# Down products of the last hidden group, token half 1: feature-major into z, or token-major tile by tile

## The edit

Half 0 of the last group stays as it is. For half 1 the weights of the group are loaded a second time, as six blocks of 128 hidden features by 1024 output features (wl), into the space of the finished activations, and split by ACT and DVE during half 0. PE turns the old z of tiles 4 to 7 during half 0 (zt_turn), and ACT copies it to the output staging. Then for each of the tiles 4 to 7 and each half of its features PE multiplies with f as the stationary operand and whole rows of wl as the moving one, so that the result lies token-major in PSUM; DVE adds it to the staged old z and sums it in the same operation (tile_add). Tiles 0 to 3 are turned between the first four of these eight. All norms are made on DVE, in the order 0, 1, 4, 2, 3, 5, 6, 7, and tiles 0 to 3 are staged in other buffers than before. The matmuls of 512 columns and the transposes are as many as before.

```diff
...
+        with ExitStack() as inner:
+            wl_lo = inner.enter_context(nc.sbuf_tensor("wl_lo", [P, FG, T], FP32R))
+            wl_hi = inner.enter_context(nc.sbuf_tensor("wl_hi", [P, FG, T], FP32R))
...
+        with over() as t:
+            t("under_tail", [P, 3 * KT + 1, T])
+            tail = t("tail", [P, 3, T])
...
         def staged(t):
-            return act_region[:, t, :]
+            if t >= TT // 2:
+                return act_region[:, 2 * FG + t - TT // 2, :]
+            return tail[:, t, :] if t < 3 else silu_buf[:]
...
+        MEANS = (0, 1, 4, 2, 3, 5, 6, 7)
         g_row, b_row = sq2, sum2
-        ON_POOL = (0, 1, 2, 4)
+        NORMED = (0, 1, 4, 2, 3, 5, 6)
...
-            for q in range(2 * KT):
-                load_down(U_LAST + q, (U_LAST + q) % 2, len(GROUPS) - 1, q % KT)
+            for q in range(KT):
+                load_down(U_LAST + q, (U_LAST + q) % 2, len(GROUPS) - 1, q)
                 if q == 1:
                     sp.dma_start(g_row[:], ln2_g.broadcast_to([P, D])).then_inc(rows_loaded, 16)
                     sp.dma_start(b_row[:], ln2_b.broadcast_to([P, D])).then_inc(rows_loaded, 16)
+                if 2 <= q < 2 + FG // 2:
+                    if q == 2:
+                        sp.wait_ge(unit_done, 2 + U_LAST)
+                    for f in (2 * q - 4, 2 * q - 3):
+                        sp.dma_start(act_region[:, f, :], w_down_v[:, F_AT[-1] + f, :]).then_inc(wl_there(f)[0], 16)
             out_v = out[0].rearrange("(t p) f -> p t f", p=P)
-            def store(t):
-                if t in ON_POOL:
-                    sp.wait_ge(out_pool, ON_POOL.index(t) + 1)
-                else:
-                    sp.wait_ge(out_dve, {3: 1, 5: 2, 6: 3}[t])
+            for n, t in enumerate(NORMED):
+                sp.wait_ge(out_dve, n + 1)
                 sp.dma_start(out_v[:, t, :], staged(t)).then_inc(out_stored, 16)
-            for t in (0, 1, 2, 3, 5, 4, 6):
-                store(t)
             for b in range(2):
-                sp.wait_ge(out_dve, 4 + b)
+                sp.wait_ge(out_dve, TT + b)
                 sp.dma_start(out_v[:, TT - 1, half(b)], staged(TT - 1)[:, half(b)]).then_inc(out_stored, 16)
             sp.wait_ge(out_stored, 16 * (TT + 1))
...
-            pool.wait_ge(rows_loaded, 32)
-            for n, t in enumerate(ON_POOL):
-                pool.wait_ge(out_rstd, t + 1)
-                own.did(g.tensor_scalar(staged(t), staged(t), out_stat(t, NEG_MEAN), out_stat(t, RSTD), ALU.add, ALU.mult))
-                own.did(g.tensor_tensor(staged(t), staged(t), g_row[:], ALU.mult))
-                g.tensor_tensor(staged(t), staged(t), b_row[:], ALU.add).then_inc(out_pool, 1)
...
+            def zt_take(i):
+                act.wait_ge(outT_done, i + 1)
+                A(staged(TT // 2 + i), bank[i % 2][:], ACT.Copy).then_inc(out_copied, 1)
+            def wide_hi(f):
+                act.wait_ge(*wl_there(f))
+                A(wl_hi[:, f, :], act_region[:, f, :], ACT.Copy).then_inc(f_hi_done, 1)
             for d in range(KT):
                 if d + 2 < KT:
-                    hi_at(U_LAST + KT + d + 2)
-                if d == 0:
-                    out_take(0)
-                    out_take(1)
-                if d == 1:
-                    out_square(0)
-                    out_square(1)
-                if d == 2:
-                    out_root(0)
-                    out_root(1)
-                    out_take(2)
-                    out_take(3)
-                if d == 3:
-                    out_square(2)
-                    out_square(3)
-                if d == 4:
-                    out_root(2)
-                    out_root(3)
-            for i in range(TT // 2):
-                out_take_first(i)
-            for t in range(TT // 2, TT):
+                    hi_at(U_LAST + d + 2)
+                if 1 <= d < 1 + FG:
+                    wide_hi(d - 1)
+                if 2 <= d < 2 + TT // 2:
+                    zt_take(d - 2)
+            def out_take(t):
+                act.wait_ge(outT_done, TT // 2 + t + 1)
+                A(staged(t), bank[2 + t % 2][:], ACT.Copy, accum_out=out_stat(t, SUM_1)).then_inc(out_copied, 1)
+            def out_square(t):
+                act.wait_ge(out_mean, MEANS.index(t) + 1)
+                A(squared(t), staged(t), ACT.Square, bias=out_stat(t, NEG_MEAN), accum_out=out_stat(t, RSTD))\
+                    .then_inc(out_sq, 1)
+            def out_root(t):
+                act.wait_ge(out_var, MEANS.index(t) + 1)
+                A(out_stat(t, RSTD), out_stat(t, RSTD), ACT.Sqrt).then_inc(out_rstd, 1)
+            out_take(0)
+            out_take(1)
+            out_square(0)
+            out_square(1)
+            out_square(4)
+            out_root(0)
+            out_root(1)
+            out_root(4)
+            out_take(2)
+            out_take(3)
+            out_square(2)
+            out_square(3)
+            out_root(2)
+            out_root(3)
+            for t in range(5, TT):
                 out_square(t)
-                if t > TT // 2:
-                    out_root(t - 1)
-            out_root(TT - 1)
+                out_root(t)
...
+            def wide_lo(f):
+                dve.wait_ge(f_hi_done, FB + f + 1)
+                v.tensor_tensor(wl_lo[:, f, :], act_region[:, f, :], f32(wl_hi[:, f, :]), ALU.subtract)\
+                    .then_inc(f_lo_done, 1)
+                if d + 2 < KT:
+                    lo_at(U_LAST + d + 2)
+                if 1 <= d < 1 + FG:
+                    wide_lo(d - 1)
+            def tile_add(i, h):
+                t = TT // 2 + i
+                dve.wait_ge(tile_made, 2 * i + h + 1)
+                dve.wait_ge(out_copied, TT // 2)
+                v.tensor_tensor_reduce(out=staged(t)[:, half(h)], in0=bank[i % 2][:, half(h)], in1=staged(t)[:, half(h)],
+                                       op0=ALU.add, op1=ALU.add, scale=1.0, scalar=0.0,
+                                       accum_out=out_stat(t, SUM_1 + h)).then_inc(tile_added, 1)
...
+            tile_add(0, 0)
+            mean_of(0)
+            mean_of(1)
+            tile_add(0, 1)
+            mean_of(4)
+            var_of(0)
+            var_of(1)
+            var_of(4)
+            out_norm(0)
+            tile_add(1, 0)
+            out_norm(1)
+            mean_of(2)
+            mean_of(3)
+            out_norm(4)
+            tile_add(1, 1)
+            var_of(2)
+            var_of(3)
+            mean_of(5)
+            out_norm(2)
+            tile_add(2, 0)
+            var_of(5)
+            out_norm(3)
+            out_norm(5)
+            tile_add(2, 1)
+            mean_of(6)
+            var_of(6)
+            tile_add(3, 0)
+            out_norm(6)
+            tile_add(3, 1)
+            mean_of(7)
+            var_of(7)
...
             A_DONE = 2 + len(GROUPS) * KT
+            def zt_turn(i):
...
+                turn_rows(bank[i % 2], TT // 2 + i, range(KT)).then_inc(outT_done, 1)
...
-            for a in range(2):
-                for d in range(KT):
-                    pe.wait_ge(acc_added, 2 + (len(GROUPS) - 1 + a) * KT + d - 1)
-                    if a + d == 0:
-                        half_pair(U_LAST, (2, 3), 0, f_split, GROUPS[-1], f_hi, f_lo,
-                                  second=lambda: pe.wait_ge(acc_added, 2 + (len(GROUPS) - 1) * KT))
-                    if a or d >= 2:
-                        half_product(U_LAST + a * KT + d, 2 + d % 2, a, None, range(GROUPS[-1]), f_hi, f_lo)
-                    if a and d in (0, 2):
-                        out_turn(d)
-                        out_turn(d + 1)
-                    if a and d == 5:
-                        pe.wait_ge(acc_added, A_DONE + KT // 2)
-                        for i in range(TT // 2):
-                            if i < 2:
-                                pe.wait_ge(out_copied, 3 + i)
-                            turn_rows(bank[i], TT // 2 + i, range(KT // 2)).then_inc(outT_done, 1)
-            pe.wait_ge(acc_added, A_DONE + KT - 1)
-            for i in range(3):
-                turn_rows(bank[i], TT // 2 + i, range(KT // 2, KT - 1))
-            pe.wait_ge(acc_added, A_DONE + KT)
-            for i in range(3):
-                turn_rows(bank[i], TT // 2 + i, range(KT - 1, KT)).then_inc(outT_done, 1)
-            turn_rows(bank[3], TT - 1, range(KT // 2, KT)).then_inc(outT_done, 1)
+                    pe.wait_ge(out_copied, TT // 2 + t - 1)
+                turn_rows(bank[2 + t % 2], t, range(KT)).then_inc(outT_done, 1)
+            def tile_half(i, h):
+                t = TT // 2 + i
+                if i < 2:
+                    pe.wait_ge(out_copied, 3 + i)
+                else:
+                    pe.wait_ge(tile_added, 2 * (i - 2) + h + 1)
+                for f in range(FG):
+                    pe.wait_ge(f_hi_done, FB + f + 1)
+                    pe.wait_ge(f_lo_done, FB + f + 1)
```

(114 more changed lines are left out.)

## The computation

```python
x = layer_norm(ALPHA * x + mix @ w_out, ln1_g, ln1_b)
gu = x @ w_gu                                 # 1024 tokens, 1024 -> 2 * 2816
ffn = (silu(gu[..., :2816]) * gu[..., 2816:]) @ w_down
return layer_norm(ALPHA * x + ffn, ln2_g, ln2_b)   # over the 1024 features of each token
```

## Where the time went without the edit

| | before |
|---|---|
| median of 3, us | 2225.86 |
| profiled execution's own time, us | 2221.97 |
| span of its trace, us | 2220.2 |
| PE busy, share of the span | 2112.3 us, 95% |
| DVE, ACT, POOL busy, us | 1103.3, 748.1, 211.4 |
| PE busy in 2080.00 to 2124.00 (44.00 us) | 44.00 us |
| PE busy in 2124.00 to 2160.00 (36.00 us: gate/up ends, half 0 of the last group) | 34.37 us |
| PE busy in 2160.00 to 2198.50 (38.50 us: half 1) | 38.32 us |
| PE busy in 2198.50 to 2220.20 (21.70 us: behind the last product) | 1.79 us |
| granted PE clock in these four stretches | 1.00, 1.00, 1.00, 0.62 |

### One profiled run, no edit

How to read it: one execution, slowest core, us unless ns; L and a number is a source line. 1 busy time by engine, 2 the same in 40 slices (tenths; PEclk the granted TensorE clock), 3 DMA queues, 4 the chain that set the end, 5 groups by cost and what they waited for, 6 DMA issues and landing times.

```text
span 2220.2 us, 25864 instructions
## 1 busy us (share of the span) xinstructions
PE 2112.3 (95%) x9826; PEld 1693.9 (76%) x9826; DVE 1103.3 (50%) x1712; ACT 748.1 (34%) x1195; POOL 211.4 (10%) x174
## 2 busy tenths in 40 slices
PE   5999999989999999999978998989999999999996
PEld 4888888878888877688855667868788888888875
DVE  7744463663234373877778874473412222221236
ACT  3311124431112444655765654332111111111124
POOL 1000002300000231112200000320000000000005
PEclk6999999999999999999979999999999999999998
DMA  8532333222111422101100002321211111111122
GB/s 297 154 116 91 98 110 86 76 62 71 40 46 48 132 79 86 50 20 38 50 27 1 1 1 105 95 67 53 62 47 43 43 57 47 45 50 52 54 83 106
DMA packets 227500, 154.75 MB, mean 70 GB/s; under 512 B 6597, under 2 KB 215638, under 8 KB 227286
## 3 DMA queue, kind: packets, MB, share of 16 engines
q1 hardware_dynamic: 220800, 134.53, 20.0%
q0 software_dynamic: 4608, 16.78, 2.3%
q10 hardware_dynamic: 2006, 2.31, 0.3%
HBM read 145.21 MB, written 8.39 MB: 69 GB/s over the span
## 4 chain that ended last, share of the span: by engine, by line
PE 81%; DVE 11%; ACT 4%; issue 2%; POOL 1%; DMA 1%; ACTq 0%; DVEq 0%; POOLq 0%; SPq 0%
PE pair L2015 44%; PE pair L2032 17%; PE pair L2251 4%; PE pair L2218 3%; PE pair L2073 3%; PE pair L2352 2%; PE pair L2320 2%; DVE act_region L1662 1%; DVE w_lo L1289 1%; PE pair L2334 1%; PE pair L2239 1%; PE pair L2044 1%; ACT proj L967 1%; ACT w_hi L744 1%; PE pair L2125 1%
## 5 line engine op out<-in xcount | busy, mean ns | idle before, releaser
L1295 DVE TENSOR_TENSOR w_lo<-w_raw,w_hi 128x1024 fp32r<-128x1024 f32 x101 | 123.8, 1226 | 675.0 <-ACT w_hi L751 674.7
L751 ACT ACTIVATE w_hi<-w_raw 128x1024 fp32r<-128x1024 f32 x102 | 108.2, 1061 | 806.3 <-PE pair L2015 767.6
L2015 PE MATMUL pair<-act_hi,w_hi 128*128 128x512 f32 x1168 | 360.3, 390 | 3.8 <-ACT v_all L907 1.8
L2015 PE MATMUL pair<-act_lo,w_hi 128*128 128x512 f32 x1168 | 359.6, 389 | 0.0
L2015 PE MATMUL pair<-act_hi,w_lo 128*128 128x512 f32 x1168 | 359.6, 389 | 0.0
L2015 PEld LDWEIGHTS pair<-act_hi,w_hi 128*128 128x128 f32 x1168 | 218.7, 188 | 51.7 <-issue 4.4
L2015 PEld LDWEIGHTS pair<-act_lo,w_hi 128*128 128x128 f32 x1168 | 219.2, 188 | 45.6
L2015 PEld LDWEIGHTS pair<-act_hi,w_lo 128*128 128x128 f32 x1168 | 219.2, 188 | 45.6
L2032 PE MATMUL pair<-act_hi,w_hi 128*128 128x512 f32 x608 | 244.1, 402 | 6.3 <-DVE w_lo L1289 3.2
L2032 PE MATMUL pair<-act_hi,w_lo 128*128 128x512 f32 x608 | 238.2, 392 | 0.0
L2032 PE MATMUL pair<-act_lo,w_hi 128*128 128x512 f32 x608 | 237.8, 391 | 0.0
(11 more groups left out here) (384 smaller groups left out, 3176.3 us busy)
## 6 DMA issues: line engine op xcount, KB each, us to landing
w_raw<-w_in SPq DMA_DIRECT2D x76, 512.0 KB, 3.8
w_raw<-w_out SPq DMA_DIRECT2D x48, 512.0 KB, 3.8
w_raw<-w_gu SPq DMA_DIRECT2D x48, 512.0 KB, 3.8
w_raw<-w_down SPq DMA_DIRECT2D x32, 384.0 KB, 3.1
act_region<-w_ada SPq DMA_DIRECT2D x16, 512.0 KB, 14.0
sq<-w_ada POOLq DMA_DIRECT2D x16, 512.0 KB, 4.5
sq_sum<-w_ada POOLq DMA_DIRECT2D x16, 512.0 KB, 4.9
yT<-x SPq DMA_DIRECT2D x8, 512.0 KB, 7.2
```

Source lines behind the costliest of these rows:

```text
L751: A(w_hi[s_][:], w_raw[s_][:], ACT.Copy).then_inc(hi_ready, 1)
L1295: v.tensor_tensor(w_lo[s_][:], w_raw[s_][:], f32(w_hi[s_][:]), ALU.subtract)\
L2015: i = mm(bank[pair][:, h * HALF:(h + 1) * HALF], w[slot][:, k, :], a[:, k, h * HALF:(h + 1) * HALF], start=(k == 0 and w is w_hi and a is ...
```

## Forecast, written ahead of the run

The prediction took PE to bound the time up to the last product, with a 21.7 us tail behind it. A product end 1.1 us later and 11.3 us less tail gave about -10.2 us: 2215.7 us, range 2209 to 2221 us.

## Timing with the edit

Run time stayed within half a per cent, down by 0.39%.

The changed kernel took 2215.05 us, the median of seven executions from 2209.32 to 2217.67 us, against 2223.37 us for the kernel before in seven beside it. The ratio is 0.9961, 95% interval 0.9949 to 0.9973: faster by 8.3 us, and by 6.0 to 11.3 us with the interval. The profiled execution took 2217.67 us, with a span of 2215.9 us (before: 2221.97 and 2220.2 us).

A forecast was written before the change was run, and what follows sets the result against it.

The forecast's parts named there:

- PE bounds the stretch: Up to the last product: PE sets the time, busy 38.32 of 38.50 us.
- the matmuls cost the same token-major: Half 1 of the last group: number of matmuls kept, 36 take 8.18 us, 4.09 us for each half product.
- The last product ends 1.1 us later: End of PE's products: transposes moved ahead add 1.8 us, about 0.6 us of waits goes; end near 2199.7 us.
- The 16 transposes: On PE: those that stood behind the last product now stand ahead of it, +1.8 us.
- The waits for weights that went with POOL: PE in half 1: about 0.6 us of waits goes, with no weight splits beside POOL's passes.
- Near 10 us of tail in place of 21.7: Behind the last product: only the second half of tile 7 is left, near 10 us in place of 21.7.
- a backlog of about 1.3 us on DVE: DVE's queue at the last product: about 1.3 us of earlier work ahead of the last tile_add.
- The other terms: Tail after the backlog: tile_add 1.0 us, mean 0.2, Square 1.35, variance and root 0.6, half passes 3.1, last store 2.5.
- Four norms more fit on DVE beside the products: DVE under the 36 us of products: four more norms fit, passes at 1.28 us and not 3.38 us.
- The second load and its splits fit under half 0: Half 0: a 3 MB load fits, with splits of 2.3 us per 4.9 us of PE.
- the way to slower: Half 0: late down weights or splits stall PE over 15 us at a lower clock, 2232 us; chance of slower 0.04.
- The sum: Whole kernel: +1.1 and -11.3 is about -10.2 us, giving 2215.7 us, 0.46% less.

## Looking back

### Why the prediction was right

The main cause of the measured gain is the shorter tail: behind the last product 21.68 us became 8.40 us, since tiles 4 to 6 are complete, and normed, while PE still multiplies. With the new products kept but the norms of tiles 4 to 7 held back to the last product, the tail was 17.09 us, and the median 2218.32 us: 8.7 of the tail's 13.3 us are this overlap, and it needs POOL out of DVE's way. Below, "the stretch" is the time from the third half product of token half 0 of the last group to the end: 84.86 us before, 72.99 us after. It is read from traces, one of each kernel and two of the changed one.

The forecast was 2215.7 us, 10.2 us less, with a range of 2209 to 2221 us; measured were 2215.05 us, and 2210.48 us when the changed kernel was timed again.

- **PE bounds the stretch, and the matmuls cost the same token-major.** Right. 36 matmuls take 8.18 us in both layouts, and PE was busy 43.48 of 43.50 us up to the last product.
- **The last product ends 1.1 us later.** Right in direction; it was 1.41 us later, counted from the start of the stretch (64.59 us in place of 63.18). The 16 transposes cost 1.75 us as forecast. The waits for weights that went with POOL were put at 0.6 us, which no row showed; they were worth 0.4 us: with POOL out alone PE reached the end of the last product in 62.76 us in place of 63.18.
- **Near 10 us of tail in place of 21.7.** Right in mechanism, mis-sized: 8.40 us. This is the step that missed. It held a backlog of about 1.3 us on DVE, counted from its queue, ahead of the last tile_add; in the trace the norm of tile 6 ended as PE did, and the tile_add followed PE by 0.02 us, in the second trace of the changed kernel too. The other terms came to 8.4 us where the forecast had 8.8: the add and its sum took 0.76 us and not 1.0, the four half passes 3.0 and not 3.1, Square with its sum 1.3, the last store 2.45.
- **Four norms more fit on DVE beside the products, at 1.28 us a pass since POOL is silent.** Right, and it was more of a condition than the forecast made of it: DVE had nothing to spare. With the tile order and POOL kept, passes took up to 3.41 us, the last tile_add came 6.6 us after PE's last product, and the stretch was 79.54 us in place of 72.99. POOL out alone gave 3.0 us, the order alone 5.3 us, both 11.9 us.
- **The second load and its splits fit under half 0; the way to slower was that they stall PE for over 15 us.** The fit was right, and the way to slower did not come: PE's idle times in half 0 up to the start of the stretch were 0.50, 0.74 and 0.36 us, against 0.50, 0.76 and 0.37 us before. From there to the last product, where the splits lie, PE was busy 64.57 of 64.59 us. The DMA did move more at this point, 143 GB/s in place of 79 over the 36 us from the same place in the code (2131.57 and 2124.00 us), but no more in all: 154.75 MB in both kernels, since the second load takes the place of half 1's own.
- **The sum.** By the traces the stretch lost 11.87 us (+1.41 and -13.28), where the forecast had 10.2 (+1.1 and -11.3). The first set of executions showed 8.3 us, the second 11.2 us. That 2215.7 and 2215.05 us lie so close is luck: three errors nearly cancel. The kernel before, at 2225.86 us in its first three executions, had a median of 2223.37 us in seven (-2.5 us), the stretch lost 1.7 us more than forecast, and the changed kernel's set ran late ahead of the stretch (+3.5 us: its median less its stretch is 2142.1 us, against 2138.5 us for the kernel before). The forecast gave 0.42 to a gain over half a per cent and 0.54 to a change within it. The whole times fell within it, 0.39% and 0.48%, while the 11.87 us of the traces are 0.53%.

For the slowing beside POOL, the Trainium skill, SBUF — State Buffer, section "Who interferes with whom", states that a DVE instruction with two SBUF inputs contends with a GpSimd instruction that reads SBUF, and that one with at most one SBUF input does not, outside DVE's 2-port modes. The traces agree: the norm passes, with two tensors from SBUF, took up to 3.41 us beside POOL's multiplications and additions and 1.28 us without POOL. The tile_add, with one of its two inputs in PSUM, took 0.69 us in both.

### What to carry to other kernels

Ask of the last stage not how long its products take but how much work cannot start before the last of them. Where the reduction behind a product runs over one axis, order the last products so that they complete that axis one tile at a time; here the same matmuls in the other order left one tile's norm behind them in place of the norms of four, at the price of 16 transposes ahead of the last product (1.75 us). Such an order puts the follow-up work on a clock: the engine that does it must keep pace tile by tile, so count its queue with the slowed durations that it has beside its neighbours, and free it of them in the same step.

### What the runs showed of the hardware

The products ahead of the stretch, which no kernel here changed, ended from 2134.4 to 2143.3 us in six traces, a spread of 8.9 us or 0.4%, about as much as the gain to be measured. The spread comes in steps at places where the granted clock dips in one trace and not in another, such as 480 to 520 us (granted 0.91 in the three traces whose stretch started after 2140 us, 1.00 and 1.00 in those that started at 2134.38 and 2136.61 us, and 0.96 in that of the kernel before, at 2135.34 us). A change at the end of a long kernel is therefore better read from its own stretch, which repeated within 0.1 us (72.99 and 72.89), than from a few whole times.

Two engines beside each other lost on both sides. With the tile order and POOL kept, POOL's multiplication of 128x1024 took 2.38 us ahead of DVE's passes and 3.23 us beside them, while DVE's passes went from 1.28 to as much as 3.4 us.
